# A layer boundary and a gated output in another order, in a two-layer backbone step

**Trace summary.** The page is one execution under the profiler, slowest core; times in us unless marked ns, Lnnn a source line. Parts: engine busy times, 40 slices in busy tenths (PEclk is TensorE's granted clock), DMA queues, the critical chain, the costliest instruction groups (busy, mean ns, idle before and its releaser), DMA issues. The chain is left out here.

```text
span 2531.6 us, 56132 instructions
## 1 busy us (share of the span) xinstructions
PE 2447.9 (97%) x23072; PEld 2332.2 (92%) x23072; DVE 1339.8 (53%) x2343; ACT 991.8 (39%) x1911; POOL 320.9 (13%) x398
## 2 busy tenths in 40 slices
PE   7999999999999999999989999999999999999998
PEld 5889889999999999989978888899999999999898
DVE  5566653677333434663555666537773344356644
ACT  4555532333234424542355455323332353255422
POOL 1322201000011101110003222100000010011000
PEclk9999999999999999999999999999999999999999
DMA  7111014111334323214221110241113332222122
GB/s 269 45 31 39 31 37 149 43 51 43 109 106 99 87 101 98 66 55 147 92 76 37 40 39 23 59 141 36 50 46 92 88 88 80 80 69 82 54 101 84
DMA packets 55734, 193.86 MB, mean 77 GB/s; under 512 B 9080, under 2 KB 9246, under 8 KB 55376
## 3 DMA queue, kind: packets, MB, share of 16 engines
q1 hardware_dynamic: 40352, 147.34, 17.3%
q0 software_dynamic: 15152, 43.24, 6.3%
HBM read 177.97 MB, written 8.39 MB: 74 GB/s over the span
## 5 line engine op out<-in xcount | busy, mean ns | idle before, releaser
L734 PE MATMUL proj<-h_hi,w_hi 128*128 128x320 f32 x3072 | 741.2, 322 | 7.4 <-DVE h_lo L2161 3.9
L734 PE MATMUL proj<-h_lo,w_hi 128*128 128x320 f32 x3072 | 704.2, 310 | 0.0
L734 PE MATMUL proj<-h_hi,w_lo 128*128 128x320 f32 x3072 | 699.2, 309 | 1.0 <-issue 1.0
L2161 DVE TENSOR_TENSOR w_lo<-raw,w_hi 128x1024 fp32r<-128x1024 f32 x232 | 289.0, 1246 | 479.4 <-ACT w_hi L1570 478.6
L734 PEld LDWEIGHTS proj<-h_hi,w_hi 128*128 128x128 f32 x3072 | 505.9, 189 | 23.4 <-issue 8.0
L734 PEld LDWEIGHTS proj<-h_lo,w_hi 128*128 128x128 f32 x3072 | 516.2, 189 | 0.0
L734 PEld LDWEIGHTS proj<-h_hi,w_lo 128*128 128x128 f32 x3072 | 513.9, 188 | 1.2 <-issue 1.2
L734 PE MATMUL mix<-area 64*64 64x64 f32 (+6 forms) x8176 | 471.4, 236 | 12.2 <-issue 5.0
L734 PEld LDWEIGHTS mix<-area 64*64 64x64 f32 (+4 forms) x8176 | 405.4, 140 | 62.5 <-issue 37.3
L1570 ACT ACTIVATE w_hi<-raw 128x1024 fp32r<-128x1024 f32 x232 | 245.9, 1060 | 534.3 <-PE proj L734 331.5
L1570 ACT ACTIVATE area<-mix 128x256 f32<-128x256 f32 (+8 forms) x462 | 189.0, 433 | 635.0 <-PE mix L734 512.1
(11 more groups left out here) (303 smaller groups left out, 2655.9 us busy)
## 6 DMA issues: line engine op xcount, KB each, us to landing
raw<-in_w_in SPq DMA_DIRECT2D x128, 512.0 KB, 3.5
raw<-in_w_mb SPq DMA_DIRECT2D x96, 512.0 KB, 3.5
raw<-in_w_mod POOLq DMA_DIRECT2D x32, 512.0 KB, 4.6
area<-in_bias POOLq DMA_DIRECT2D x64, 128.0 KB, 4.5
raw<-in_w_out SPq DMA_DIRECT2D x16, 512.0 KB, 3.5
out_x<-area SPq DMA_DIRECT2D x10, 512.0 KB, 2.6
merged<-in_w_mod SPq DMA_DIRECT2D x8, 512.0 KB, 10.9
area<-area POOLq DMA_DIRECT2D x64, 64.0 KB, 1.9
```

Source lines behind the costliest of these rows:

```text
L734: return T.matmul(out, l, r, start=start, stop=stop)
L2161: return V.tensor_tensor(out, a_, b_, op)
```

**Starting point.**

| what | before |
|---|---|
| median of three runs | 2535.65 us |
| the profiled execution's own time | 2533.15 us |
| its span | 2531.6 us |
| TensorE matmul busy | 2447.9 us (97%) |
| TensorE weight load busy | 2332.2 us (92%) |
| VectorE busy | 1339.8 us (53%) |
| ScalarE busy | 991.8 us (39%) |
| GpSimd busy | 320.9 us (13%) |

**Reference program.**

```python
h = rmsnorm(x, g_pre) * (1.0 + scale) + shift       # scale, shift, gate from the condition
proj = h @ w_in                                     # blocks of 128 columns
qkv = silu(dwconv(pa[..., :3 * BR_W], conv_w))      # branch A
g = -exp(a_log) * softplus(ab[:, 0] + dt_bias)      # decays, from 16 columns of proj
beta = sigmoid(ab[:, 1])
o = chunked gated delta rule over chunks of 128, in both directions
ya = rmsnorm(o, norm_g) * silu(z)                   # the gated output of a head
... three more branches ...
y = sum(sigmoid(h @ w_merge + b_merge) * (branch @ w_branch)) @ w_out
x = x + gate * rmsnorm(y, g_post)
```

**Change tried.** At the boundary, TensorE turns the third tile ahead of the last quarters of the output product, and the fifth tile in the middle of a half block. ScalarE modulates the third tile ahead of copying a weight block, and only half of the fifth tile; VectorE modulates the other half, and its weight splits move behind other work. In layer two, the half block (1, 1) and the first eighth of the third block stand ahead of the decay matmuls, six eighths behind the first of them and the last eighth behind the second. Layer two's second block is copied and convolved ahead of the decays, and its SiLU stands ahead of the last exponentials. In branch A of both layers, the low half of a head's gated output is computed behind the copies of level 2.

```diff
@@ -800,7 +800,7 @@
                         last = mm(M[0:32, at:at + HALF], ab_both[:, k, :], h_lo_v[:, k, of], False, k == KT - 1)
                     return last
 
-                def half_block(n, x):
+                def half_block(n, x, before_lo=None):
 
                     of = slice(HALF * x, HALF * x + HALF)
                     out = psum_a[n % 2][:, 512 * x:512 * x + HALF]
@@ -808,6 +808,8 @@
                     for k in range(KT):
                         mm(out, w_hi[:, n, k, :], h_hi_v[:, k, of], k == 0, False)
                         mm(out, w_hi[:, n, k, :], h_lo_v[:, k, of], False, False)
+                    if before_lo:
+                        before_lo()
                     pe.wait_ge(lo_ready.sem, lo_ready.at(1, n + 1))
                     for k in range(KT):
                         last = mm(out, w_lo[:, n, k, :], h_hi_v[:, k, of], False, k == KT - 1)
@@ -887,16 +889,15 @@
                     pe.wait_ge(h_ready.sem, h_ready.at(1, TILES))
                     half_block(0, 1).then_inc(block_done.sem, block_done.step)
                     ab_half(1, 1).then_inc(ab_mm.sem, ab_mm.step)
+                    half_block(1, 1).then_inc(block_done.sem, block_done.step)
+                    piece = project(1, 2, 2, 2, 2, KT)
+                    piece(0)
                 pe.wait_ge(ab_row.sem, ab_row.at(layer, 1))
                 for t in range(TILES):
                     last = mm(M[:, AB_AT + 16 * t:AB_AT + 16 * t + 16], tmp640[0:32, 128 * t:128 * t + 128], fold_16[:, :])
                 last.then_inc(ab_t.sem, ab_t.step)
-                if layer:
-                    half_block(1, 1).then_inc(block_done.sem, block_done.step)
-                else:
-                    piece(1)
-                    piece(2)
-                    piece(3)
+                for i in range(1, 7 if layer else 4):
+                    piece(i)
                 pe.wait_ge(ab_v.sem, ab_v.at(layer, 2))
                 g = ab_s[:, 0:40]
                 for d in range(2):
@@ -1099,7 +1100,10 @@
                         last = mm(at(1792, d), decTs[par][:, d, t, :], vn[:, d, :])
                     last.then_inc(A_oa.sem, A_oa.step)
 
-                unit(0, 0, 2)
+                if layer:
+                    piece(7)
+                else:
+                    unit(0, 0, 2)
                 for u in range(3):
                     A_front(0, u)
                 eighths(0, 3, 0, 2)
@@ -1540,17 +1544,16 @@
                 if layer == 0:
                     turn_tile(1)
                 out_quarter(3, 3).then_inc(out_second.sem, out_second.step)
-                out_quarter(2, 4).then_inc(block_done.sem, 2 * block_done.step)
                 if layer == 0:
                     turn_tile(2)
+                out_quarter(2, 4).then_inc(block_done.sem, 2 * block_done.step)
                 out_quarter(3, 4).then_inc(out_second.sem, out_second.step)
                 if layer == 0:
                     pe.wait_ge(y_taken.sem, y_taken.at(0, 4))
                     pe.wait_ge(h_ready.sem, h_ready.at(1, 3))
                     half_block(0, 0)
                     turn_tile(3)
-                    half_block(1, 0)
-                    turn_tile(4)
+                    half_block(1, 0, lambda: turn_tile(4))
                     pe.wait_ge(ab_split.sem, ab_split.at(1, 1))
                     pe.wait_ge(ht_raw.sem, ht_raw.at(1, 4))
                     ab_half(1, 0)
@@ -1750,19 +1753,26 @@
                 A_hi(2)
                 if layer == 0:
                     lam_exp(0)
+                else:
+                    A_take(0, 1)
                 act.wait_ge(ab_v.sem, ab_v.at(layer, 1))
                 A.activation(ab(9), ab(7), ACT.Exp, scale=-1.0)
                 A.activation(exp_alog[:, :], vecs[:, layer, V_ALOG:V_ALOG + 8], ACT.Exp)
                 A.activation(ab(8), ab(8), ACT.Exp, scale=-1.0)
                 A.drain()
                 A.activation(ab(8), ab(8), ACT.Ln, bias=1.0).then_inc(ab_l.sem, ab_l.step)
-                A_take(0, 1)
+                if layer:
+                    A_hi(3)
+                    A_silu(0, 0, 2)
+                else:
+                    A_take(0, 1)
                 act.wait_ge(ab_v.sem, ab_v.at(layer, 3))
                 A.activation(ab(2), ab(8), ACT.Exp)
                 A.activation(ab(3), ab(3), ACT.Exp)
                 A.activation(ab(4), ab(7), ACT.Exp).then_inc(gc_e.sem, gc_e.step)
-                A_hi(3)
-                A_silu(0, 0, 2)
+                if layer == 0:
+                    A_hi(3)
+                    A_silu(0, 0, 2)
                 A_take(0, 2)
                 for u in range(3):
                     A_front(0, u)
@@ -2099,7 +2109,7 @@
                     act.wait_ge(mod_ready.sem, mod_ready.at(1, KT))
                     act.wait_ge(xt_mm.sem, xt_mm.at(1, t + 1))
                     A.drain()
-                    for k in range(KT):
+                    for k in range(KT // 2 if t == 4 else KT):
                         at = 1024 * (t % 2) + 128 * k
                         last = A.activation(tile_f32[:, t, 128 * k:128 * k + 128], M[:, at:at + 128], ACT.Identity,
                                             scale=g_scale[:, k, g:g + 1], bias=mods[:, 1, k, g:g + 1])
@@ -2128,8 +2138,8 @@
                     x_squares(2)
                     modulated_tile(1)
                     y_squares(3)
+                    modulated_tile(2)
                     split_hi(1, 0, 0)
-                    modulated_tile(2)
                     x_squares(3)
                     y_squares(4)
                     split_hi(1, 1, 1)
@@ -2187,10 +2197,15 @@
                 dve.wait_ge(hi_ready.sem, hi_ready.at(layer, n + 1))
                 tt(w_lo[:, s, :, :], raw[:, r, :, :], w_hi[:, s, :, :].bitcast(f32), ALU.subtract).then_inc(lo_ready.sem, lo_ready.step)
 
-            def split_y(h, sig):
+            def split_y_hi(h):
 
                 fence()
                 V.tensor_copy(y_hi[:, h, :], tmp640[:, :])
+
+            def split_y(h, sig, whole=True):
+
+                if whole:
+                    split_y_hi(h)
                 fence()
                 tt(y_lo[:, h, :], tmp640[:, :], y_hi[:, h, :].bitcast(f32), ALU.subtract).then_inc(sig.sem, sig.step)
 
@@ -2422,7 +2437,7 @@
                     dve.wait_ge(A_ot.sem, A_ot.at(layer, h + 1))
                     fence()
                     V.scalar_tensor_tensor(tmp640[:, :], at[:, 0:NT], vec(V_GDN), A_zb[h % 2], ALU.mult, ALU.mult).then_inc(A_ox.sem, A_ox.step)
-                    split_y(h, A_y)
+                    split_y_hi(h)
 
                 A_convolve(0, 0)
                 if layer == 0:
@@ -2436,6 +2451,8 @@
                 fence()
                 V.tensor_copy(halves(tmp640[0:32, :]), banks(M, 1024)[0:32]).then_inc(ab_row.sem, ab_row.step)
                 A_lo(2)
+                if layer:
+                    A_convolve(0, 1)
                 dve.wait_ge(ab_t.sem, ab_t.at(layer, 1))
                 src = M[:, AB_AT:AB_AT + 80].rearrange("p (t d k h) -> p k d h t", t=5, d=2, k=2)
                 for d in range(2):
@@ -2459,7 +2476,8 @@
                 V.tensor_scalar(ab(AB_NEG_MID), M[:, GC_AT + 104:GC_AT + 144], -1.0, None, ALU.mult)
                 fence()
                 tt(ab(3), ab(7), ab(8), ALU.subtract).then_inc(ab_v.sem, ab_v.step)
-                A_convolve(0, 1)
+                if layer == 0:
+                    A_convolve(0, 1)
                 dve.wait_ge(gc_e.sem, gc_e.at(layer, 1))
                 mul(ab(5), ab(1), ab(2)).then_inc(ab_done.sem, ab_done.step)
                 A_lo(3)
@@ -2484,6 +2502,8 @@
                     if h:
                         A_out(h - 1, psum_a[int(h == HEADS - 1)])
                     update(h, 2)
+                    if h:
+                        split_y(h - 1, A_y, False)
                     if more:
                         A_convolve(h + 1, 0)
                     update(h, 3)
@@ -2527,6 +2547,7 @@
                 A_out_normed(HEADS - 1)
                 argument_turns()
                 A_out(HEADS - 1, M)
+                split_y(HEADS - 1, A_y, False)
                 argument_rest()
 
                 def split_merged(k):
@@ -2915,6 +2936,13 @@
                     fence()
                     tt(lo, f, hi.bitcast(f32), ALU.subtract).then_inc(h_ready.sem, h_ready.step)
 
+                def modulated_half(t):
+                    dve.wait_ge(xt_mm.sem, xt_mm.at(1, t + 1))
+                    for k in range(KT // 2, KT):
+                        at = 1024 * (t % 2) + 128 * k
+                        V.tensor_scalar(tile_f32[:, t, 128 * k:128 * k + 128], M[:, at:at + 128], g_scale[:, k, 1:2], mods[:, 1, k, 1:2], ALU.mult, ALU.add)
+                    fence()
+
                 out_lo(2)
                 out_lo(3)
                 if layer == 0:
@@ -2957,15 +2985,16 @@
                     tile_split(1)
                     x_added(3)
                     tile_split(2)
-                    split_lo(1, 0, 0)
```

(8 more changed lines are left out.)

**Effect.** Run time stayed within half a per cent, down by 0.32%.

The changed kernel takes 2527.19 us, the median of ten runs (2525.23 to 2528.64), against 2535.27 us for the kernel before in ten runs beside it (2533.43 to 2538.53). The ratio is 0.9968 with a 95% interval of 0.9958 to 0.9977: it is faster by 8.1 us, or 0.3%.

What follows compares the result with a forecast made beforehand. TensorE, busy for 97% of the span, was taken to bound the kernel. Gains of 12.1 us, less new waits of 0.9 and 2.3 us, gave a net gain of 8.9 us: 2526.7 us, range 2522.5 to 2530.8.

Steps and rivals of the forecast that it cites:

- wait ahead of the first half block: TensorE's 2.5 us at the layer boundary, for the third tile's split; modulating that tile before a weight-block wait removes it all.
- wait for the fifth tile's normalising: TensorE's 2.3 us at the layer boundary; normalising the fifth tile ahead of a weight split and the fourth tile's split removes it.
- wait for the fifth tile's low half: TensorE's 2.8 us at the layer boundary; two engines sharing the tile's modulation leave about half, 1.4 us gained.
- wait for the decay rows: TensorE's 2.4 us for the copied rows; the second half block and an eighth of the third block cover it all.
- new wait at the fourth tile's turn: At the layer boundary, TensorE comes sooner to this turn and waits there: an estimated 0.9 us lost.
- new waits in the front of branch A: Layer two: third block's copy and fourth block's low half wait behind the later exponentials and a table load; some 2.3 us lost.
- granted clock at the boundary: With fewer gaps TensorE's clock stays up: 3.5 us gained, about 2.2 us of it after the decay-row wait.
- gated output's low half: Moving it shortens a chain that other matmuls mostly cover: under 1 us either way, taken as zero.
- The way to a slower kernel: Later exponentials hold up layer two's whole front at half clock, costing more than all four waits: 2541 us; slower 0.02.
- the four waits: TensorE's waits at the layer boundary before the change: first half block, fifth tile normalised, its low half, decay rows; 10.0 us together.

**Why the prediction was right.**

The forecast was 2526.7 us (2522.5 to 2530.8); 2527.19 us were measured. The main cause of the gain is that TensorE waits less at the boundary between the layers. On the same 422 matmuls there, its time without a matmul fell from 10.55 to 4.93 us, which is 5.6 us, and the matmuls themselves took 59.02 instead of 61.73 us, 2.7 us less, because the engine was at low clock for less time (mean granted clock 0.93 before and 0.97 after). Most of the gain comes from the new order at the end of layer one: with that part alone the kernel took 2528.9 us (ratio to the kernel before 0.9973), with the new order at the start of layer two alone 2534.43 us (ratio 0.9994, with 1 inside its interval).

Each step of the forecast beside what the traces show:

| step | forecast | shown |
|---|---|---|
| wait ahead of the first half block | 2.5 us gained | 2.53 to 0.39 us: 2.1 gained |
| wait for the fifth tile's normalising | 2.3 gained | 2.28 us, gone |
| wait for the fifth tile's low half | 1.4 gained | 2.80 to 1.76 us: 1.0 gained |
| wait for the decay rows | 2.4 gained | 2.42 us, gone |
| new wait at the fourth tile's turn | 0.9 lost | 0.61 us lost |
| new waits in the front of branch A | 2.3 lost | 0.54 to 2.05 us: 1.5 lost |
| granted clock at the boundary | 3.5 gained | 61.73 to 59.02 us for 422 matmuls: 2.7 gained |
| gated output's low half | none | none shown |
| sum | 8.9 | 8.4 (8.33 between two marked instructions) |

The sum is closer than its terms. The gains were forecast at 12.1 us and were 10.5 us, the losses at 3.2 us and were 2.1 us; that these errors partly cancel is luck.

- The wait ahead of the first half block was put down to "issue" in the profile. It was read from the code as a wait for the third tile's split. That holds. With the third tile's modulation ahead of the weight copy, the modulation began 8.8 us behind the start of the third tile's squares instead of 11.6 us. The split ended 1282.14 - 1267.46 = 14.7 us behind them instead of 1282.42 - 1265.93 = 16.5 us, and the wait fell to 0.39 us. The split gained less than the modulation because VectorE was now busy when the modulation ended, at 1279.17 us: it was adding the fourth tile to x, and began the split at 1280.16 us. This is where 0.4 us of the forecast went.
- The fifth tile's low half was the most uncertain size: "about half stays" was 1.76 of 2.80 us.
- The step on the clock had its size too large by 0.8 us and its reason only in part. It counted one stretch of low clock, behind the wait for the decay rows, and said that the clock would stay up. By windows of 5 us, each counted with the share of the clock that it lacks, there were two stretches before, 1.7 us behind the wait ahead of the first half block and 3.45 us behind the wait for the decay rows. After the change one of 1.7 us is left, behind the new wait of 1.84 us in the front. With only the end of layer one in the new order, the stretch behind the decay rows' wait stayed and cost 5 x (0.39 + 0.29) = 3.4 us, and the one behind the first wait was gone. With only the start of layer two in the new order it was the other way round: the first stretch stayed (1.7 us), but another of 1.7 us stood at 1300 us behind a wait of 2.8 us that the kernel before passes at full clock. So the stretches follow waits, but not every wait has one, and by estimate this term could as well have come out 1.7 us larger or smaller.
- The forecast said that the decays' exponentials, now behind SiLU, would hold up the copy of the third block and open a gap in the front. The gap is there and has this cause: the copy began at 1317.15 us, right behind the last exponential (1317.02 us), and the copies behind it ended the wait of 1.84 us. Its size was 1.5 us and not 2.3 us. But the order is no cost that could be saved. With SiLU behind the exponentials and everything else kept, one table load fewer, the kernel took 2531.07 us (ratio 0.9978), not less than the changed one: the exponentials have to wait for the decay sums, and SiLU behind them holds up the first turn for 3.13 us. The front has a gap in either order, 2.3 us of waits with SiLU first and 3.4 us with it last.
- The way to a slower kernel, the late exponentials holding up the front at half clock, did occur in small: a wait of 1.84 us and 1.7 us of lost clock by the windows. That is 3.5 us against the 10.0 us of the four waits.
- Moving the gated output's low half was taken as worth nothing. With this part alone put back, the kernel took 2528.69 us (ratio 0.9971, and 0.9968 for the full change), and the distance across the boundary was 63.90 us against 63.95 us. No gain is shown to come from it.

Two things stand beside the sum. In the profiled execution of the changed kernel 1.7 us were lost by the windows at 1225 us to a stretch of low clock ahead of the boundary, and it reached the first marked instruction 1.53 us late. So the spans differ by 7.1 us and not by 8.3 us. And the share of the gain that comes from the clock scatters between executions. The mean granted clock of the span was 0.9965 over ten executions of the changed kernel and 0.9950 over 27 of the kernel before. No run held the clock fixed, but executions with the same mean granted clock can be compared: at 0.996 four of the kernel before took 2534.1 us in the mean and six of the changed one 2527.6 us, and at 0.997 one took 2533.05 us and three 2526.8 us. That is 6.5 and 6.3 us at an equal clock, of the 9.1 us between the medians of the 27 and the ten. Most of the gain is therefore there without the clock. The size is rough, as the clock is given in steps of 0.001, and a step goes with 1 to 2.2 us in the kernel before.

The Trainium skill ("TensorE: Matmul & The Clock Gate", section "What's actually happening") says that the array's clock has two levels, 2.4 and 1.2 GHz, set by how busy the engine has lately been. The trace agrees as far as it goes: matmuls of 320 columns start 0.27 us apart up to 1285.86 us and 0.15 us apart from 1286.18 us on in the kernel before, and the window from 1310 to 1315 us, which lies wholly in the other slow stretch of that kernel, is granted 0.50. The starts, in the first of the two stretches:

```profile
1285.59 0.47 PE L734 MATMUL proj<-h_lo,w_hi 128*128 128x320 f32 x1
1285.86 0.35 PE L734 MATMUL proj<-h_hi,w_hi 128*128 128x320 f32 x1
...
1286.18 0.31 PE L734 MATMUL proj<-h_hi,w_hi 128*128 128x320 f32 x1
1286.33 0.31 PE L734 MATMUL proj<-h_lo,w_hi 128*128 128x320 f32 x1
```

**What to carry to other kernels.**

- Where one engine is busy for 97% of the span, list its waits in the stretch that a change touches, say for each what it waits for in the new order, and add the new waits that the earlier arrival opens. Here that gave 8.9 us against 8.3 us shown, with errors of 1.6 and 1.1 us in gains and losses that partly cancelled.
- Compare two kernels between two instructions that both have, and not between two times. Between equal times the waits seemed to be 5.5 us after the change, on equal work they were 5.1 us, and only the marked stretch with its 422 matmuls separates waits (5.6 us) from clock (2.7 us).
- Work that is ready should not stand in an engine's queue behind a wait for something late. The third tile's modulation stood behind a wait for a weight buffer, and moving it took 2.1 us off TensorE's waits; SiLU behind exponentials that wait for TensorE turned a 0.21 us wait into one of 3.13 us, and took a wait of 1.84 us away, even though that order saves a table load of 1.28 us.
- A wait of the matmul engine can cost more than its own length: here low clock behind the waits of one boundary cost an estimated 5.15 us on top of 10.8 us of waits.

**What the runs showed of the hardware.**

- A wait of the same length does not always end in the same clock. Both kernels wait 1.7 us at 1224 to 1226 us, in the same instructions; the one before went on at full clock (1.00 in the window), the one after at 0.74. The wait of 2.80 us that ends at 1300.68 us in the kernel before was followed by full clock (1.00 from 1300 to 1305 us), the same wait with only the start of layer two in the new order by a window at 0.70. By the windows, most stretches of low clock around the boundary cost 1.7 or 1.75 us, and the longest ones twice that: 3.45 us in the kernel before and 3.4 us with only the end of layer one in the new order. So one profiled execution can be off by this much from another of the same kernel; 27 executions of the kernel before spread over 6.3 us.
- A change of function on ScalarE cost no more than its load here. In the full change the load starts at 1315.46 us, behind a SiLU that started at 1314.16 us and took 1.28 us, and the exponential starts at 1316.76 us, 0.02 us behind the load's 1.28 us. The Trainium skill ("ScalarE: Activation LUTs", section "What ACT_TABLE_LOAD costs") gives the same 1.28 us for the load and adds a drain of about 1.38 us to every change; these rows show no such time, and the measurement decides here.
